# Attention of the first block: where the compressions and idle products stand, and when VectorE weighs the first kind's sums

## The chip, the cores and the metric

One core of a Trainium2 chip runs the whole kernel in one launch. The metric is the device time in microseconds, the median of several executions of the same program. A profiled execution gives the trace; it is one more execution with a time of its own.

## The reference

Two transformer blocks on 256 tokens of width 1024, batch 1, float32. The change lies in the first block's attention. There eight heads of width 64 attend in the "NSA" manner: to compressed keys, to selected blocks of 64 keys and to a window of 512; with 256 tokens and four blocks all blocks are selected, so the last two are causal attentions with keys and values of their own. Eight more heads ("DSA") attend to the 64 keys that an index score selects. The compressed keys are 15 per group, made from overlapping blocks of 32 tokens:

```
blocks = kv[:, blk] + pe[None, None, :, None, :]        # 15 blocks of 32 tokens x 64, two groups
flat   = blocks.transpose(0, 1, 3, 2, 4).reshape(B, n_cmp, G, CMP_LEN * dh)   # 2048 wide
return jax.nn.gelu(flat @ w1) @ w2                      # w1: 2048 x 128, w2: 128 x 64
...
o = g[..., 0:1] * o_cmp + g[..., 1:2] * o_slc + g[..., 2:3] * o_win
```

This is done for keys and for values. The outputs of the sixteen heads go through w_out, a residual and a feed-forward net of width 4096. The second block has other attentions and a layer that gathers 16 of 16384 experts for each token and head; it is not touched.

## The kernel before

Five engines run programs written out by hand, joined by semaphores. TensorE's first attention (`attention`, line 880) goes over 24 units: eight heads of each of three kinds, ("slc", h), ("win", h), ("dsa", h), in that order. A step i of its loop has four parts. `scores(i)` makes the scores of unit i for two blocks of 128 tokens, in bank 0 or 1, with a mask product behind each. `beside(i)` does other work of the block (`beside1`, line 1034). `turn(i-1)` transposes the probabilities of the unit before into bank 2 or 3; ahead of them come idle products, whose result nobody reads: a bf16 128x128 identity against 256 columns, `FILLED.get(i)` of them, overwritten by the transposes. In units 13, 15, 20, 23 and 24 (MOD_AT) eight products with one column follow for the modulation vector. `values(i-2)` multiplies the transposed probabilities with the values, into banks 4 and 5 for slc and dsa, 6 and 7 for win, and ends with a drain. "Unit i" in this text is step i of this loop.

What stands beside: in unit 12 the transposes ("kcT",) and ("vcT",) in banks 4 and 5, in 13 and 14 the two compressions (`compress`, line 987), in 16 the small second products ("kcmp",), ("vblk",), in 17 the compressed scores (15 columns each), in 20 their transposes, in 21 four 512-column instructions of ("Oc", tb), in 24 and 25 the memory transposes. A compression multiplies 16 blocks of the weight tile ("cmp1", which) with 45 columns of `kvT`, each as two instructions, and its drain gives the tile's slot in the ring of four back to SyncE.

VectorE's loop (line 2511) first takes the row maxima of unit i, then runs `after1(i - 2)` (line 2535; j = i there is the unit number): copies of kcT and vcT (`compress_copied`, units 12 and 13), rounds of the search for the 64 best keys (`key_round`, ROUNDS_AT), multiply-adds of the modulation's weight tiles (`weigh`, WEIGH_AT), and, in units 10 and 11, `coefficients` and `weighted`, which multiply the sums of the first kind in banks 5 and 4 with their weights and so free the banks. ScalarE does the exponentials and copies the transposed probabilities; its two `hidden` passes over the compressions stand in unit 15. SyncE loads the ring's tiles in a fixed order, each behind the release of the one four before. GpSimd weighs four other modulation tiles. Banks are given in a plan made in advance (`psum_plan`); TensorE's `begin` waits until the bank's user before was read.

Of the kernel before, what the change touches and what calls it, by code (L numbers as in the profile page):

```python
# [28 lines left out]
T = 256  # L29
# [126 lines left out]
def psum_plan():  # L156
# [86 lines left out]
    for h in range(1, PEER_HEADS):  # L243
# [9 lines left out]
            for i in WEIGH_UNITS}  # L253
ROUNDS_AT = {3: (0, 1), 4: (2, 3), 5: (4, 5), 6: (6,), 9: (7, 8), 10: (9, 10), 11: (11,), 12: (12,), 13: (13,),
             14: (14, 15)}
FILLED = {0: 6, 13: 18, 14: 18, 16: 10, 17: 14, **{i: 6 for i in (*range(7, 13), 15, *range(18, 25))}}
PAIR_GROUPS = ((0, 0), (5, 1), (1, 2), (6, 3), (4, 6))
BESIDE = {0: tuple((("L", n), (4, 5, 2, 3)[n]) for n in range(4)), 1: ((("in", 1, 0), 6), (("in", 1, 1), 7)),
          9: ((("pairT", 2), 6), (("pairT", 3), 7)), 12: ((("kcT",), 4), (("vcT",), 5)),
# [47 lines left out]
def build(nc, x_in, mem_in, pos_in, vec_in, ident_in, const_in, gain_in, w_in, uv_in, out):  # L307
    with ExitStack() as ctx:
# [409 lines left out]
        def _(pe):  # L718
# [13 lines left out]
            def arrived(*names):  # L732
                for name in names:
                    n = TILE_AT[name]
                    pe.wait_ge(loaded[n % RING], 16 * (n // RING + 1))
# [248 lines left out]
                        last = both_halves(ps, slice(g * T + tb * P, g * T + (tb + 1) * P), src[:, tb, a:a + HD])  # L984
                end(last, (which,))

            def compress(which):

                arrived(("cmp1", which, 0))
                pe.wait_ge(s_kv, which + 1)  # L990
                w1 = km(("cmp1", which, 0), P)
                ps = begin(("cmp", which))
                for m in range(16):
                    last = mm(ps[:, 0:45], w1[:, m, :], kvT[which][:, :, 2 * m:2 * m + 225:16],
                              start=(m == 0), stop=(m == 15))
                end(last, ("cmp", which))
                pe.drain().then_inc(w_used, 1)

            def index_scores(n):

# [9 lines left out]
            def compressed_scores():  # L1010

                out_ = [begin(("Sc", g)) for g in range(2)]
                for tb in range(TB):
                    for r in range(4):
                        c = (tb * 4 + r) * 16
                        for g in range(2):
                            rows = slice(g * HD, (g + 1) * HD)
                            last = mm(out_[g][:, c:c + N_CMP], pairT[rows, PAIR_QN + r, tokens(tb)],
                                      kcmpT[rows, 0:N_CMP])
                            if tb == 1 and r == 3:  # L1020
                                end(last, ("Sc", g))

            def memory_block(q):

                ps = begin(("memT", q))
                for tb in range(TB):
                    pe.wait_ge(s_xn, 2 + tb + 1)
                    for kk in range(2):
                        k = 2 * q + kk
                        last = nc.tensor.transpose(ps[:, kk * T + tb * P:kk * T + (tb + 1) * P],  # L1030
                                                   tmp[:, tb, k * P:(k + 1) * P], ident[:, :])
                end(last, ("memT", q))

            def beside1(i):
# [17 lines left out]
                if i == 12:  # L1052
                    compress_rows("kcT", rot, ROT_KC * HD)
                    compress_rows("vcT", plain, PL_VC)
                if i == 13 or i == 14:
                    compress(i - 13)
                if i == 15:
                    wait_read(pe, ("pairT", 2))
                    wait_read(pe, ("pairT", 3))
# [1079 lines left out]
        def _(dve):  # L2139
# [395 lines left out]
            def after1(i):  # L2535

                j = i + 2
                if j == 0:
                    low_parts(("in", 1, 0))
                if j == 1:  # L2540
                    wait_read(dve, ("in", 4, 0))
                    wait_read(dve, ("in", 4, 1))
                    for tb in range(TB):
                        link(ts(wsc[:, tb, :], plain[:, tb, PL_WI:PL_WI + 4], IDX_SCALE, None, ALU.mult))
                    index_sum(0)
                if j == 2:
                    index_sum(1)
                if j == 5:
                    low_parts(("in", 1, 1))
                if j == 7:  # L2550
                    rotated(1, 0)
                if j == 8:
                    rotated(1, 1)
                    nc.vector.memset(coef[:, 0:1], 0.0).then_inc(s_rot, 1)
                if j == 12 or j == 13:
                    compress_copied(j - 12)
                if j == 16:
                    compressed_values()
                if j == 19:
                    compressed_zeroed()  # L2560
                for r in ROUNDS_AT.get(i + 2, ()):
                    key_round(r)
                for name, kk in WEIGH_AT.get(i + 2, ()):
                    weigh(name, (kk,))
                if j == 17:
                    compressed_added()
                if i == 8:
                    coefficients("slc", 1)
                    weighted("slc", ("O", "slc", 1), 1, 0, False)
                if i == 9:  # L2570
                    weighted("slc", ("O", "slc", 0), 0, 0, False)
                if j == 22:
                    coefficients("cmp", 0)
                    weighted("cmp", ("Oc", 0), 0, 0, True)
                if j == 23:
                    weighted("cmp", ("Oc", 1), 1, 0, True)
                if i == 16:
                    coefficients("win", 2)
                    weighted("win", ("O", "win", 0), 0, 0, True)
                if i == 17:  # L2580
                    weighted("win", ("O", "win", 1), 1, 0, True)
# [569 lines left out]
```

## Time and profile before

| | us |
|---|---|
| median of 3 runs | 1314.93 |
| the three runs | 1314.93 to 1318.59 |
| profiled execution | 1318.1 |
| its span, first to last instruction | 1316.3 |
| TensorE busy in the span | 1151.4 (87%) |
| VectorE, ScalarE, GpSimd busy | 849.6, 481.4, 556.3 |
| first attention, units 12 to 23 | 134.18 to 208.29 |

Times in the trace count from the span's start. PE is TensorE, DVE VectorE, ACT ScalarE, POOL GpSimd, SP SyncE; L and a number is a line of the kernel.
### The profile page before, as it was taken

The numbers are of one execution on the slowest core, as the hardware profiler recorded it, in microseconds if no ns is written. First come the engines' busy times: TensorE is split into PE (matmuls) and PEld (weight loads), VectorE is DVE, ScalarE is ACT, GpSimd is POOL, SyncE is SP. The second block draws the span as 40 slices with busy tenths as digits, with TensorE's granted clock in tenths as the row PEclk, the third lists the DMA queues.
The fourth block names the chain that finished last, engine by engine and source line by source line (L and its number), as shares of the span: only waits on it lengthen the run. The fifth ranks groups of instructions, "written<-read, shape, count | busy, mean of one in ns | idle before, by whom it ended". The sixth has DMA issues, their size and how long they took to land.

```text
span 1316.3 us, 14185 instructions
## 1 busy us (share of the span) xinstructions
PE 1151.4 (87%) x4922; PEld 751.9 (57%) x4922; DVE 849.6 (65%) x1825; ACT 481.4 (37%) x1055; POOL 556.3 (42%) x479
## 2 busy tenths in 40 slices
PE   6889899899999989999968888878978889878787
PEld 3667777699978689877733343433434434333333
DVE  5777556555452378675796767767677666776554
ACT  3363133555644566665321222212221222221212
POOL 1457332476677545423433433333433334333330
PEclk8899887999999999999989998889989989888889
DMA  9533331644566443322499999999999999999994
GB/s 383 213 143 128 127 130 66 254 161 164 188 239 240 161 160 130 127 81 96 183 422 422 420 422 421 421 421 421 421 421 420 421 421 421 421 421 421 422 421 203
DMA packets 53464, 381.18 MB, mean 290 GB/s; under 512 B 6160, under 2 KB 6544, under 8 KB 7568
## 3 DMA queue, kind: packets, MB, share of 16 engines
q0 software_dynamic: 36864, 268.45, 49.1%
q1 hardware_dynamic: 15664, 111.00, 22.7%
q8 instruction: 39, 0.64, 0.2%
q10 hardware_dynamic: 864, 0.82, 0.2%
q14 instruction: 33, 0.27, 0.1%
HBM read 379.20 MB, written 1.05 MB: 289 GB/s over the span
## 4 chain that ended last, share of the span: by engine, by line
PE 47%; DMA 32%; DVE 13%; ACT 3%; issue 3%; POOL 1%; PEldq 1%; PEld 0%; SPq 0%; DVEq 0%; ACTq 0%
DMA arena<-uv_dram,arena 22%; PE bank L774 16%; PE bank L1548 11%; PE bank L738 7%; PE row_bank L774 7%; DMA ring<-uv_dram,arena 3%; PE row_bank L738 2%; DMA ada<-uv_dram,arena 2%; DMA memT<-uv_dram,arena 2%; DMA mix_rows<-uv_dram,arena 2%; DVE gain_rows_in L3017 2%; DVE arena L2349 1%; PE bank L1483 1%; PE bank L863 1%; POOL v_lo L2131 1%
## 5 line engine op out<-in xcount | busy, mean ns | idle before, releaser
L1548 PE MATMUL bank<-arena 128*128 128x512 f32 x684 | 339.1, 647 | 88.5 <-ACT arena L2059 88.1
L2131 POOL TENSOR_TENSOR v_lo<-ring,d_hi 128x512 fp32r<-128x512 f32 x189 | 269.8, 1442 | 285.6 <-ACT d_hi L1641 217.0
L1548 PEld LDWEIGHTS bank<-arena 128*128 128x128 f32 x684 | 138.6, 207 | 272.8 <-issue 162.6
L2121 POOL DMA_INDIRECT arena<-uv_dram,arena x171 | 161.9, 947 | 293.8 <-PE bank L1548 271.8
L1641 ACT CAST d_hi<-ring 128x512 fp32r<-128x512 f32 x200 | 120.7, 620 | 137.1 <-PE bank L774 79.9
L3017 DVE SCALAR_TENSOR_TENSOR gain_rows_in<-arena,row_bank 128x1024 f32<-128x1024 f32 x86 | 104.9, 1219 | 76.0 <-DMA arena<-uv_dram,arena 76.0
L2051 ACT ACTIVATE arena<-arena 128x4 f32<-128x4 f32 (+1 forms) x67 | 13.8, 205 | 376.4 <-DVE gain_rows_in L3017 374.8
L2211 DVE TENSOR_TENSOR v_lo<-ring,d_hi 128x512 fp32r<-128x512 f32 x63 | 59.0, 937 | 128.8 <-ACT d_hi L1641 119.6
L3017 DVE SCALAR_TENSOR_TENSOR arena<-arena,row_bank 128x1024 f32<-128x1024 f32 x85 | 103.6, 1219 | 47.9 <-DMA arena<-uv_dram,arena 47.9
L2059 ACT ACTIVATE arena<-ident,arena 128x128 f32<-128x128 f32 x256 | 82.0, 390 | 108.6 <-DVE arena L3024 108.3
L1548 PE MATMUL bank<-ring,arena 128*128 128x512 f32 x136 | 67.2, 637 | 11.3 <-ACT arena L2059 11.3
L738 PE MATMUL bank<-arena 128*128 128x128 f32 (+6 forms) x462 | 69.3, 300 | 3.4 <-issue 1.3
L738 PEld LDWEIGHTS bank<-arena 128*128 128x128 f32 (+1 forms) x462 | 58.8, 198 | 13.4 <-issue 8.7
L774 PE MATMUL bank<-hT_hi,d_hi 128*128 128x256 f32 x208 | 59.5, 286 | 2.1 <-DVE arena L2656 1.1
L774 PE MATMUL bank<-hT_lo,d_hi 128*128 128x256 f32 x208 | 58.8, 283 | 0.0
L774 PE MATMUL bank<-hT_hi,v_lo 128*128 128x256 f32 x208 | 58.8, 283 | 0.0
L774 PE MATMUL row_bank<-hT_hi,d_hi 128*128 128x256 f32 x192 | 55.6, 290 | 3.2 <-DVE hT_lo L2198 2.4
L774 PE MATMUL row_bank<-hT_hi,v_lo 128*128 128x256 f32 x192 | 55.0, 287 | 0.0
L774 PE MATMUL row_bank<-hT_lo,d_hi 128*128 128x256 f32 x192 | 55.0, 286 | 0.0
L1548 PEld LDWEIGHTS bank<-ring,arena 128*128 128x128 f32 x136 | 27.0, 202 | 47.1 <-issue 32.1
L2121 POOL DMA_INDIRECT ring<-uv_dram,arena x34 | 32.7, 961 | 47.6 <-PE bank L1548 46.6
L774 PE MATMUL bank<-d_hi,hT_hi 128*128 128x512 f32 (+1 forms) x128 | 49.9, 390 | 3.1 <-POOL v_lo L2131 2.0
(439 smaller groups left out, 2320.4 us busy)
## 6 DMA issues: line engine op xcount, KB each, us to landing
ring<-w_dram SPq DMA_DIRECT2D x93, 1024.0 KB, 4.8
arena<-w_dram SPq DMA_DIRECT2D x9, 1024.0 KB, 10.5
arena<-uv_dram,arena POOLq DMA_INDIRECT x171, 24.1
x<-x_dram SPq DMA_DIRECT2D x1, 1024.0 KB, 5.7
arena<-mem_dram SPq DMA_DIRECT2D x1, 1024.0 KB, 17.0
out_dram<-x SPq DMA_DIRECT2D x2, 512.0 KB, 5.1
arena<-const_dram SPq DMA_DIRECT2D x1, 868.0 KB, 17.5
ring<-uv_dram,arena POOLq DMA_INDIRECT x34, 23.8
```

What stands on the lines that cost most here:

```text
L738: return nc.tensor.matmul(out_, lhsT, rhs, start=start, stop=stop)
L774: last = nc.tensor.matmul(out_, l, m, start=start and part == 0, stop=stop and part == 2, skip_group_check=True)
L863: last = nc.tensor.matmul(ps[g * HD:(g + 1) * HD, :], vcol("c", 4 * half + kk).to_broadcast([P, HD]), w[:, kk, :], start=(half == 0 and kk ...
L1483: last = nc.tensor.matmul(ps[:, c * T:(c + 1) * T], w[:, k, c * P:(c + 1) * P], hT[:, k, :], start=(k == 0 and c == 0), stop=(k == KD - 1) ...
L1548: last = nc.tensor.matmul(acc[tb, c][:, :], diag[:, s % N_DIAG, :], expert_rows(s)[:, D + c * 512:D + (c + 1) * 512], start=False, stop=(s ...
L1641: nc.scalar.copy(d_hi[:, r, :], dense_quarter(d, r)).then_inc(s_dhi, 1)
L2051: nc.scalar.activation(acts[:, cols], dots[:, cols], ACT.Gelu).then_inc(s_gelu, 1)
L2059: nc.scalar.activation(diag[:, s % N_DIAG, :], ident[:, :], ACT.Copy, scale=coefs[:, s:s + 1]).then_inc(s_diag, 1)
L2121: nc.gpsimd.indirect_dma_start(expert_rows(s), None, uv_in, bass.IndirectOffsetOnAxis(ap=ids[:, s:s + 1], axis=0)).then_inc(s_got[s % ROWS ...
L2131: nc.gpsimd.tensor_tensor(v_lo[:, r, :], dense_quarter(d, r), d_hi[:, r, :], ALU.subtract).then_inc(s_dpl, 1)
L2211: tt(v_lo[:, 3, :], dense_quarter(d, 3), d_hi[:, 3, :], ALU.subtract).then_inc(s_dvl, 1)
L3017: stt(dotted[s % 2], expert_rows(s)[:, 0:D], 1.0, row_bank[:, :], ALU.mult, ALU.mult, accum_out=dots[:, s:s + 1]).then_inc(s_dot, 1)
```

## The change

The table of idle products becomes six in every unit from 7 to 24 (18 in units 13 and 14, 10 in 16 and 14 in 17 before). Two constants are new, and off: IDLE_BETWEEN would put an idle product behind each product of a compression or of the compressed scores, IDLE_LATE some ahead of the memory transposes. The first compression does products 0 to 10 in unit 13 and 11 to 15 in unit 14, the second 0 to 4 in unit 14 and 5 to 15 in unit 15. On VectorE the weighing of the first kind's sums moves ahead of the key rounds and multiply-adds of its unit, and token block 0 is done in unit 10, block 1 in unit 11, the other way round than before.

```diff
--- before.py
+++ after.py
@@ -253,7 +253,9 @@
             for i in WEIGH_UNITS}
 ROUNDS_AT = {3: (0, 1), 4: (2, 3), 5: (4, 5), 6: (6,), 9: (7, 8), 10: (9, 10), 11: (11,), 12: (12,), 13: (13,),
              14: (14, 15)}
-FILLED = {0: 6, 13: 18, 14: 18, 16: 10, 17: 14, **{i: 6 for i in (*range(7, 13), 15, *range(18, 25))}}
+FILLED = {0: 6, **{i: 6 for i in range(7, 25)}}
+IDLE_BETWEEN = False
+IDLE_LATE = 0
 PAIR_GROUPS = ((0, 0), (5, 1), (1, 2), (6, 3), (4, 6))
 BESIDE = {0: tuple((("L", n), (4, 5, 2, 3)[n]) for n in range(4)), 1: ((("in", 1, 0), 6), (("in", 1, 1), 7)),
           9: ((("pairT", 2), 6), (("pairT", 3), 7)), 12: ((("kcT",), 4), (("vcT",), 5)),
@@ -984,17 +986,27 @@
                         last = both_halves(ps, slice(g * T + tb * P, g * T + (tb + 1) * P), src[:, tb, a:a + HD])
                 end(last, (which,))
 
-            def compress(which):
-
-                arrived(("cmp1", which, 0))
-                pe.wait_ge(s_kv, which + 1)
+            def idle(ps):
+
+                nc.tensor.matmul(ps[:, T:2 * T], identb, ident[:, :].bitcast(BF16), start=True, stop=True,
+                                 skip_group_check=True)
+
+            def compress(which, ms):
+
+                if ms[0] == 0:
+                    arrived(("cmp1", which, 0))
+                    pe.wait_ge(s_kv, which + 1)
+                    begin(("cmp", which))
                 w1 = km(("cmp1", which, 0), P)
-                ps = begin(("cmp", which))
-                for m in range(16):
-                    last = mm(ps[:, 0:45], w1[:, m, :], kvT[which][:, :, 2 * m:2 * m + 225:16],
-                              start=(m == 0), stop=(m == 15))
-                end(last, ("cmp", which))
-                pe.drain().then_inc(w_used, 1)
+                ps = banks[PLAN[("cmp", which)][0]]
+                for m in ms:
+                    last = nc.tensor.matmul(ps[:, 0:45], w1[:, m, :], kvT[which][:, :, 2 * m:2 * m + 225:16],
+                                            start=(m == 0), stop=(m == 15), skip_group_check=True)
+                    if m == 15:
+                        end(last, ("cmp", which))
+                        pe.drain().then_inc(w_used, 1)
+                    elif IDLE_BETWEEN:
+                        idle(ps)
 
             def index_scores(n):
 
@@ -1015,14 +1027,19 @@
                         c = (tb * 4 + r) * 16
                         for g in range(2):
                             rows = slice(g * HD, (g + 1) * HD)
-                            last = mm(out_[g][:, c:c + N_CMP], pairT[rows, PAIR_QN + r, tokens(tb)],
-                                      kcmpT[rows, 0:N_CMP])
+                            last = nc.tensor.matmul(out_[g][:, c:c + N_CMP], pairT[rows, PAIR_QN + r, tokens(tb)],
+                                                    kcmpT[rows, 0:N_CMP], start=True, stop=True,
+                                                    skip_group_check=True)
                             if tb == 1 and r == 3:
                                 end(last, ("Sc", g))
+                        if IDLE_BETWEEN and not (tb == 1 and r == 3):
+                            idle(out_[0])
 
             def memory_block(q):
 
                 ps = begin(("memT", q))
+                for _ in range(IDLE_LATE):
+                    idle(ps)
                 for tb in range(TB):
                     pe.wait_ge(s_xn, 2 + tb + 1)
                     for kk in range(2):
@@ -1052,8 +1069,13 @@
                 if i == 12:
                     compress_rows("kcT", rot, ROT_KC * HD)
                     compress_rows("vcT", plain, PL_VC)
-                if i == 13 or i == 14:
-                    compress(i - 13)
+                if i == 13:
+                    compress(0, range(11))
+                if i == 14:
+                    compress(0, range(11, 16))
+                    compress(1, range(5))
+                if i == 15:
+                    compress(1, range(5, 16))
                 if i == 15:
                     wait_read(pe, ("pairT", 2))
                     wait_read(pe, ("pairT", 3))
@@ -2558,17 +2580,17 @@
                     compressed_values()
                 if j == 19:
                     compressed_zeroed()
+                if i == 8:
+                    coefficients("slc", 1)
+                    weighted("slc", ("O", "slc", 0), 0, 0, False)
+                if i == 9:
+                    weighted("slc", ("O", "slc", 1), 1, 0, False)
                 for r in ROUNDS_AT.get(i + 2, ()):
                     key_round(r)
                 for name, kk in WEIGH_AT.get(i + 2, ()):
                     weigh(name, (kk,))
                 if j == 17:
                     compressed_added()
-                if i == 8:
-                    coefficients("slc", 1)
-                    weighted("slc", ("O", "slc", 1), 1, 0, False)
-                if i == 9:
-                    weighted("slc", ("O", "slc", 0), 0, 0, False)
                 if j == 22:
                     coefficients("cmp", 0)
                     weighted("cmp", ("Oc", 0), 0, 0, True)
```

## Rows read from the trace of the kernel before

**Rows 1.** The page: span, and the chain that ended last, by engine
```profile
span 1316.3 us, 14185 instructions
...
PE 47%; DMA 32%; DVE 13%; ACT 3%; issue 3%; POOL 1%; PEldq 1%; PEld 0%; SPq 0%; DVEq 0%; ACTq 0%
```

**Rows 2.** Stages: us, busy of each engine, clock, DMA share, GB/s
```profile
134.18:208.29 74.11, 69.48 (x460) 54.77 (x461) 40.24 (x97) 21.05 (x72) 25.20 (x18) 0.84 0.34 129
208.29:222.90 14.61, 13.03 (x61) 11.71 (x62) 9.00 (x23) 4.11 (x12) 0.65 (x1) 0.55 0.18 72
...
660.00:1316.30 656.30, 540.23 (x1256) 247.46 (x1256) 449.08 (x1104) 157.90 (x406) 229.47 (x243) 0.92 0.99 410
```

**Rows 3.** Who waited for whom, TensorE, 90 to 218 us: total, times, longest
```profile
PE bank L738 <- DVE arena L2492: 3.1, 1, 3.1
```

**Rows 4.** VectorE in order of time, units 10 to 12: start, us
```profile
131.71 0.42 DVE L2476 MAX8 stat<-arena 128x8 f32<-128x256 f32 x1
...
134.46 0.25 DVE L2503 RECIPROCAL stat<-stat 128x16 f32<-128x16 f32 x1
...
134.96 0.69 DVE L2492 TENSOR_TENSOR arena<-bank,stat 128x512 f32<-128x512 f32 x1
...
137.99 0.69 DVE L2492 TENSOR_TENSOR arena<-bank,stat 128x512 f32<-128x512 f32 x1
138.71 0.62 DVE L2520 TENSOR_REDUCE stat<-row_bank 128x1 f32<-128x128 f32 x2
```

**Rows 5.** TensorE unit by unit (12, 13, ...): us, busy, clock, DMA share, GB/s
```profile
134.18:143.86 9.68, 6.48 (x54) 0.82 0.52 188
143.86:154.54 10.68, 10.49 (x74) 0.84 0.33 127
154.54:166.10 11.56, 11.38 (x65) 0.70 0.27 92
...
170.26:176.08 5.82, 5.74 (x32) 0.71 0.43 169
176.08:183.75 7.67, 7.56 (x61) 0.78 0.35 147
183.75:186.91 3.16, 3.08 (x21) 1.00 0.00 0
...
190.08:194.35 4.27, 4.19 (x31) 1.00 0.73 305
194.35:200.92 6.57, 6.49 (x25) 0.74 0.28 85
```

**Rows 6.** TensorE in short stretches within units 12, 13, 17, 21
```profile
138.73:141.50 2.77, 2.77 (x26) 0.50 0.94 293
145.13:148.30 3.17, 3.17 (x30) 1.00 0.02 8
...
149.22:151.70 2.48, 2.48 (x12) 0.50 0.45 152
...
177.49:179.05 1.56, 1.56 (x29) 1.00 0.81 336
179.55:182.50 2.95, 2.95 (x16) 0.50 0.00 0
196.20:199.50 3.30, 3.30 (x9) 0.50 0.16 20
```

**Rows 7.** TensorE in order of time, units 17 and 19
```profile
177.49 2.13 PE L738 MATMUL bank<-arena 64*128 64x15 f32 x32
...
188.23 0.82 PE L738 MATMUL bank<-ident,arena 128*128 128x256 bf16 x6
188.89 0.49 PE L903 MATMUL bank<-ident,arena 128*128 128x128 f32 x3
```

**Rows 8.** The same in unit 24, behind the fall of 209.9 us
```profile
210.16 1.49 PE L738 MATMUL bank<-ident,arena 128*128 128x256 bf16 x6
...
213.65 1.52 PE L738 MATMUL bank<-arena 128*128 128x64 f32 x6
```

## The prediction

> **What bounds the kernel now.** The page comes first: span 1316.3 us, and a chain of waits in which TensorE holds 47% and DMA 32% [rows 1]. The stages show where each rules: the expert stage from 660 us on moves 410 GB/s with the DMA queues 0.99 busy and is not touched; the first attention, 134 to 208 us, where every edit lies, has TensorE busy 69.5 of 74.1 us at a mean granted clock of 0.84, and the stretch after it runs at 0.55 [rows 2]. The list of who waited for whom shows one real wait of TensorE there: 3.1 us for a VectorE multiply of line 2492 [rows 3]. So in this stage time is TensorE's own work, one wait, and the clock. Units without extras take 3.16 us at a clock of 1.00; units 12 to 17 and 21 stand at 0.70 to 0.84 [rows 5]. The short stretches show two levels only, 1.00 (2.4 GHz) and 0.50 (1.2 GHz) [rows 6]. A unit's time is counted from one score pass to the next.
>
> **The wait in unit 12.** The transposes of ("kcT",) need bank 4, the sums of the first kind for token block 0. VectorE multiplies block 1 first (134.96) and block 0 one unit later (137.99) [rows 4]; the transposes start at 138.73 [rows 3, 6]. After the change coefficients and block 0 stand ahead of the rounds: 131.71, where the rounds began, plus 0.50 for the coefficients (134.46 to 134.96) and 0.69 for the multiply gives 132.9, long before TensorE asks at 134.18 + 1.27 = 135.45 (a score pass is 1.27 us: 143.86 to 145.13 [rows 5, 6]). 3.28 us of idling go. What is late next is bank 5: block 1 comes behind the reduction of unit 11, 136.2 + 0.7 = 136.9, and TensorE is at ("vcT",) some 0.9 us into the transposes, at 136.3: a new wait of 0.6. VectorE does the same work in both units, so its later reductions don't move; the key rounds of unit 10 come 1.2 us later, but their mask is read only in unit 16; the copy of kcT ends at 138.7 + 0.5 + 1.5 = 140.7 (reduction, and two copies estimated at the 0.69 of the multiply [rows 4]), and TensorE wants it at 139.8 + 1.27 = 141.1. Behind the idling the transposes ran at 0.50 [rows 6]: 2.8 us, half of which comes back, 1.4. Unit 12 becomes 9.68 - 3.28 - 1.4 + 0.6 = 5.6 and unit 13 starts at 139.8 instead of 143.86.
>
> **The idle products.** Thirty-six of 256 columns go: 12 in unit 13, 12 in 14, 4 in 16, 8 in 17. Six take 188.23 to 188.89 = 0.65 us at 2.4 GHz, 0.109 each; six take 210.16 to 211.44 = 1.28 at 1.2 GHz, 0.213 each (the transposes behind the first start at 188.89; those behind the second 1.28 later) [rows 7, 8]. They stood mostly at 0.50 [rows 6], so 5 to 7.6 us of TensorE's own time go.
>
> **The spreading.** The 64 instructions of 45 columns stay 64; the stretch of 3.17 us from 145.13 shows 30, the last mask and one just starting among them: 0.112 us each [rows 6]. Two drains before, two after, 0.3 us each: of the 4.09 us from 145.13 to the first idle product at 149.22, 29 products at 0.11 and 3 at 0.21 leave 0.27. 22, 20 and 22 now stand in units 13, 14 and 15. The second weight tile is given back a unit later; SyncE's next load into its slot feeds GpSimd's weighing of ("ada", 7, 1), read in unit 23, seven units on: nothing. If that cover were gone, unit 23's column products would wait for one load and four weighings. ScalarE's two hidden passes of unit 15 wait for the second compression about as long as its table load lasts: nothing, at most 1 us. Two constants that are off add no instruction.
>
> **Sum with the clock held at 2.4 GHz.** Plain unit 3.16; eight column products 0.89 (unit 20's 4.27 less 3.16, less two transposes at 0.11) [rows 5]. Unit 13: 3.16 + 22 x 0.112 + 0.89 = 6.5. Unit 14: 3.16 + 2.24 + 0.3 = 5.7. Unit 15: 3.16 + 2.46 + 0.3 + 0.89 = 6.8. Unit 16: 3.8 (0.6 of small products). Unit 17: 5.1 (score products of 15 columns, 2.13 from 177.49 on [rows 7], less what the low clock took). Units 18 to 20: 3.16 + 3.16 + 4.27. Unit 21: 6.57 less half of 3.30 = 4.9 [rows 5, 6]. Together 43.4, so unit 22 starts at 183.2 instead of 200.92: 17.7 us earlier.
>
> **The clock.** That sum doesn't stand, I think. Rows show what came before each fall: the idling of unit 12; 28 products of 45 columns (1.00 until 148.3, 0.50 from there); the 15-column scores of unit 17 (1.00 until 179.05, then 0.50); in unit 21 column products, values and a score pass (0.50 from 196.2) [rows 5, 6]. And what came before each rise: 12 to 18 idle products without a gap in 13 and 14, 10 and 14 in 16 and 17, the four-instruction 512-column run of unit 21. No row shows a rise behind a unit with only six idle products; the stretch from 208.29 on has six and small work, and lies at 0.55 for 14.6 us [rows 2, 8]. The change keeps every kind of work before which the clock fell and takes out the runs behind which it rose. Unit 13 now ends as unit 21 began, and unit 14 adds 20 thin products: I place the fall there, at about 148.4, and the next rise behind the 512-column products of unit 21, 181.2 on the schedule above. That is 32.8 us of work; pauses (a drain of 0.25 per unit, two of 0.3) are 2.4 of it, 30.4 are stretched. By how much: idle products double (0.65 to 1.28), and six value products, which with three transposes and the drain fit into 1.19 at 2.4 GHz (188.89 to 190.08), take 1.52 alone [rows 5, 7, 8]. A score pass is seen in no row at 0.50; it costs between 1.27 (nothing more) and 2.54. I take the doubling, as all forms seen double. So +30.4, and the net is -17.7 + 30.4 = +12.7. With score passes unstretched seven of them give back 8.9: +3.8. From 208 us to 223 the clock is at 0.55 already and the work doesn't change; the dense stages behind are TensorE's own, so the shift passes to the end. One fall more or less there is worth 1.7 either way.
>
> The profiled execution took 1318.1 us around its span of 1316.3, 3.2 above the median of 1314.93 (three runs, 1314.93 to 1318.59). 1318.1 + 12.7 = 1330.8 by it; by the median 1327.5, which I give.
>
> The Trainium skill ("TensorE: Matmul & The Clock Gate", section "Why this matters for your kernels") advises leaving no idle gap between bursts so that the clock stays up. By that rule the change, which removes the gap and adds none, would hold 2.4 GHz; the trace disagrees, since the clock fell at 148.3 and 179.05 within busy stretches [rows 6].
>
> **Rivals.**
> A, earlier fall: unit 13's thin products already bring it down, at 141.6. 6.6 us more are stretched: +19, 1334. For it: unit 13 is where the fall was before. Against: twelve transposes and idle products stand close before them now.
> B, late fall: the spread products are diluted enough by idle products and transposes, which is what they get in three units, and the clock falls only at the 15-column scores of unit 17, about 165.9. Then 15.3 - 1.1 = 14.2 are stretched: -3.5, 1311.4. For it: units 13 to 15 hold 22 thin products for every nine full ones, against 32 before them in one run. Against: the column products beside.
> C, six are enough: clock falls five times and rises after each as before, 1.65 each (3.30 us at 0.50): -17.7 + 8.3 = -9.4, 1305.5. Against: units 13 and 14 needed 12 idle products to rise.
> D, only idling brings the clock down: -17.7, 1297. It is the skill's rule as a mechanism; rows 6 speak against it.
> E, VectorE stays the one awaited: the wait moves to bank 5 whole and the fall with it; within 3 us of before.
>
> **Chances.** Forecast 0.45, its own range 1318 to 1332; A 0.20; B 0.13; C 0.12; D 0.05; E 0.05. The point of decision between the signs is where the clock falls for good: before unit 17 it is slower. A change of 0.3% (4 us) is what a measurement of this kernel can tell. Slower: forecast, A and 0.01 of E = 0.66. Faster: D, 0.10 of C, 0.07 of B = 0.22. Within: 0.12. Range 1307 to 1337: it leaves out D, half of C, and little above A.
>
> **What would show it.** Wait: TensorE's wait for line 2492 before ("kcT",) gone, one under 1 us before ("vcT",), unit 13 starting near 139.8. Idle products: 108 instead of 144. Clock: 0.50 from unit 14 through unit 20 without a break, plain units 18 and 19 at 6 us instead of 3.16; at 3.16 the forecast is wrong. Score pass: 2.54 at 0.50. Unit 22 starting near 213.6. Expert stage as long as before. Wrong by more than 4 us if the clock rises again before unit 21.

## The result: 0.4% faster where 1% slower was forecast

Over 20 executions each the changed kernel has a median of 1314.18 us (1300.32 to 1321.33) and the kernel before 1316.47 us (1314.07 to 1319.88); the ratio is 0.9961, with a 95% interval of 0.9944 to 0.9977. The changed kernel's slowest execution lies over 1.5% above its fastest, is taken as a slow one and is left out of the ratio. By the ratio the kernels are 5.1 us apart, by their means 4.6 (1312.2 against 1316.8), by their medians 2.3: five executions of the changed kernel at 1309.1 or less pull its mean. The forecast was 1327.5 us, +12.6 against a median of 1314.93. The scatter is a result too: 21 us for the changed kernel (18.5 without the slow one), 6 for the one before. Over its 20 executions time and mean granted clock are tied with a correlation of -0.91: 1300.3 us at a clock of 0.949, 1321.3 at 0.933.

Profiled execution: 1314.55 us around a span of 1312.7, against 1318.1 and 1316.3. The page's head and its line of the chain by engine are those of [rows 1] but for 3.6 us and 73 instructions (the 36 idle products and their 36 weight loads are 72 of them):

```profile
span 1312.7 us, 14112 instructions
...
PE 47%; DMA 32%; DVE 13%; ACT 3%; issue 3%; POOL 1%; PEldq 1%; PEld 0%; SPq 0%; DVEq 0%; ACTq 0%
```

TensorE unit by unit, the answer to [rows 5]: us, busy, granted clock, DMA share, GB/s. The first line is unit 12, the last but one units 22 and 23, the last the tail up to the first product of the output projection.

```profile
133.08:139.27 6.19, 5.26 (x54) 1.00 0.10 13
139.27:145.73 6.46, 6.38 (x51) 1.00 0.77 316
145.73:155.07 9.34, 9.00 (x42) 0.57 0.29 112
155.07:167.56 12.49, 12.00 (x52) 0.50 0.26 85
167.56:174.15 6.59, 6.51 (x28) 0.50 0.72 280
174.15:183.47 9.32, 9.21 (x53) 0.50 0.07 30
183.47:188.67 5.20, 5.12 (x21) 0.57 0.02 8
188.67:191.84 3.17, 3.08 (x22) 1.00 0.95 380
191.84:196.11 4.27, 4.19 (x31) 1.00 0.48 201
196.11:200.99 4.88, 4.80 (x25) 1.00 0.11 13
200.99:208.37 7.38, 7.06 (x51) 1.00 0.34 135
208.37:219.00 10.63, 7.42 (x62) 1.00 0.27 99
```

The reader is to see three things. Units 12 and 13 take 12.7 us where they took 20.4. Units 14 to 17, all but their first 1.3 us, run at half clock and take 37.7 where they took 29.2 with 24 idle products more. Units 12 to 21 together are 1.2 us longer than before (67.9 against 66.7), and since this execution was 1.1 us early when it came to unit 12, both stand level at unit 22, 201.0 and 200.9 us. What makes the 3.6 us stands behind it, a tail at a clock of 1.00 that takes 10.6 us where the 14.6 of [rows 2] ran at 0.55.

The same stretch of TensorE in order of time, around the fall and the rise (start, us):

```profile
147.00 2.31 PE L1003 MATMUL bank<-arena,ring 128*128 128x45 f32 x10
149.56 2.33 PE L1003 MATMUL bank<-arena,ring 128*128 128x45 f32 x10 [0.26 <-issue]
151.70 1.47 PE L740 MATMUL bank<-ident,arena 128*128 128x256 bf16 x6
...
183.47 2.48 PE L740 MATMUL row_bank<-arena 64*128 64x128 f32 x6
185.75 1.49 PE L740 MATMUL bank<-ident,arena 128*128 128x256 bf16 x6
187.03 0.85 PE L905 MATMUL bank<-ident,arena 128*128 128x128 f32 x3
187.67 0.92 PE L740 MATMUL bank<-arena 128*128 128x64 f32 x6
```

Ten instructions of the compression last 2.31 us here; the same ten last 1.28 in an execution whose clock stayed up (the run with two idle products in units 18 and 19, below). So the clock fell as they began. Unit 18's six idle products take 1.28 (185.75 to 187.03), and its value products take 0.92, between the 0.78 of full and the 1.38 of half clock (181.99): during them it rose.

The wait that the VectorE part aims at, TensorE's list of who waited for whom (total, times, longest), the answer to [rows 3]:

```profile
PE bank L740 <- DVE arena L2514: 0.8, 1, 0.8
```

It is the new one, ahead of the second set of transposes. On VectorE, in order of time, the coefficients and block 0 are done before the rounds begin, and block 1 right behind the next reduction, as a comparison with [rows 4] shows:

```profile
130.62 0.24 DVE L2525 RECIPROCAL stat<-stat 128x16 f32<-128x16 f32 x1
...
131.63 0.69 DVE L2514 TENSOR_TENSOR arena<-bank,stat 128x512 f32<-128x512 f32 x1
...
135.65 0.68 DVE L2514 TENSOR_TENSOR arena<-bank,stat 128x512 f32<-128x512 f32 x1
```

### The profile page after: what moved, and what is told of

Same layout as the page of the kernel before. It is cut to its first block, busy times and chain, and to the rows that moved or that the text cites. A ratio compares the mean times of both kernels' runs of the same rounds, so it can differ in the third digit from the quotient of the medians.

```text
span 1312.7 us, 14112 instructions
## 1 busy us (share of the span) xinstructions
PE 1141.5 (87%) x4886; PEld 748.2 (57%) x4886; DVE 851.0 (65%) x1825; ACT 481.4 (37%) x1055; POOL 556.0 (42%) x479
## 4 chain that ended last, share of the span: by engine, by line
PE 47%; DMA 32%; DVE 13%; ACT 3%; issue 3%; POOL 1%; PEldq 1%; PEld 0%; SPq 0%; DVEq 0%; ACTq 0%
DMA arena<-uv_dram,arena 20%; PE bank L776 16%; PE bank L1570 10%; PE row_bank L776 7%; PE bank L740 6%; DMA ring<-uv_dram,arena 6%; PE row_bank L740 3%; DMA ada<-uv_dram,arena 2%; DMA memT<-uv_dram,arena 2%; DMA mix_rows<-uv_dram,arena 2%; DVE gain_rows_in L3039 2%; DVE arena L2371 1%; PE bank L1505 1%; PE bank L1003 1%; PE bank L865 1%
## 5 line engine op out<-in xcount | busy, mean ns | idle before, releaser
L1570 PE MATMUL bank<-arena 128*128 128x512 f32 x684 | 334.3, 640 | 90.6 <-ACT arena L2081 90.1
L740 PE MATMUL bank<-arena 128*128 128x128 f32 (+5 forms) x430 | 67.0, 302 | 3.4 <-issue 1.3
L1505 PE MATMUL bank<-hT,ring 128*128 128x256 f32 x224 | 52.4, 379 | 0.0
```

Of the source, the lines that this page charges most:

```text
L740: return nc.tensor.matmul(out_, lhsT, rhs, start=start, stop=stop)
L1505: last = nc.tensor.matmul(ps[:, c * T:(c + 1) * T], w[:, k, c * P:(c + 1) * P], hT[:, k, :], start=(k == 0 and c == 0), stop=(k == KD - 1) ...
L1570: last = nc.tensor.matmul(acc[tb, c][:, :], diag[:, s % N_DIAG, :], expert_rows(s)[:, D + c * 512:D + (c + 1) * 512], start=False, stop=(s ...
```

## The experiments

The parts one by one came first, then the steps on the clock. Edits are to the changed kernel unless it is said that they are to the one before; for those, the changed file was taken with its other parts set back, and the edit is printed as it stands against the kernel before. In all of them the theory is that TensorE's granted clock sets what an edit is worth, its rival that only the products and waits themselves count.

### The parts alone

The kernel before with only VectorE's part:

```diff
+                if i == 8:
+                    coefficients("slc", 1)
+                    weighted("slc", ("O", "slc", 0), 0, 0, False)
+                if i == 9:
+                    weighted("slc", ("O", "slc", 1), 1, 0, False)
                 for r in ROUNDS_AT.get(i + 2, ()):
...
-                if i == 8:
-                    coefficients("slc", 1)
-                    weighted("slc", ("O", "slc", 1), 1, 0, False)
-                if i == 9:
-                    weighted("slc", ("O", "slc", 0), 0, 0, False)
```

> The kernel before with only VectorE's part: sums of the first kind weighed ahead of the rounds, block 0 first. Clock theory (TensorE's granted clock falls behind idling and behind runs of thin products, rises behind runs of idle or 512-column products, and this decides): the wait of 3.3 us becomes 0.8, and the fall behind it, 1.4 us, goes too: 4 us faster than before, 0.997. Rival (only TensorE's products and waits count, the clock's levels are chance that evens out): 2.4 us faster, 0.998.

Measured: 1315.09 us, ratio 0.9976 (0.9962 to 0.9991), 3.2 us by the ratio. The interval holds both the 4 us of the theory and the 2.4 of the rival, so the time does not decide between them. In its profile the wait is 0.8 us too, and the fall behind the idling is gone: unit 12 runs at 1.00 and the first fall comes in unit 13.

The kernel before with only the idle products cut:

```diff
-FILLED = {0: 6, 13: 18, 14: 18, 16: 10, 17: 14, **{i: 6 for i in (*range(7, 13), 15, *range(18, 25))}}
+FILLED = {0: 6, **{i: 6 for i in range(7, 25)}}
```

> The kernel before with only the idle products cut to six in units 13, 14, 16 and 17. Clock theory: the compressions still bring the clock down in units 13 and 14 and no long run brings it back, so it stays at 0.50 through unit 17 at least, mostly to unit 21: 36 idle products (5 to 7 us) saved, 18 to 30 us of work stretched against 12 before: 5 to 15 us slower. Rival: 4 to 7 us faster.

Measured: 1331.55 us, ratio 1.0089 (1.0062 to 1.0116), 12 us slower by the ratio, 14 by the medians. Its TensorE unit by unit, the lines being units 14, 17, 18, 19 and 20:

```profile
155.40:168.00 12.60, 12.42 (x53) 0.50 0.18 62
...
182.00:191.30 9.30, 9.22 (x53) 0.50 0.16 64
191.30:197.00 5.70, 5.59 (x22) 0.50 0.14 29
197.00:202.60 5.60, 5.57 (x21) 0.50 0.82 347
202.60:209.10 6.50, 6.37 (x32) 0.63 0.00 0
```

Plain units 18 and 19 take 5.7 and 5.6 us at half clock, with the six idle products of the change in each. The clock is at 0.50 from unit 13 to unit 20, rises there at 207.2 and falls again under the 512-column products of unit 21. This is nearly the course that the forecast described, in another kernel. The rival, faster by 4 to 7, falls.

The kernel before with only the compressions spread (11 products of the first in unit 13; 5 and 5 in 14; 11 of the second in 15):

```diff
-                if i == 13 or i == 14:
-                    compress(i - 13)
+                if i == 13:
+                    compress(0, range(11))
+                if i == 14:
+                    compress(0, range(11, 16))
+                    compress(1, range(5))
+                if i == 15:
+                    compress(1, range(5, 16))
```

> The kernel before with only the compressions spread over units 13 to 15, idle products 18, 18, 6, 10, 14 as before. Clock theory: thin products stand next to denser work, one or two falls of the three from 148 to 165 us go, 1.7 us each: 1 to 4 us faster. Rival: no change, since the same instructions run.

Measured: 1318.68 us, ratio 1.0001 (0.9986 to 1.0017). No change: here the rival is right. Its clock in units 12 to 14 was 0.68 on the mean, not better than the 0.78 of [rows 5].

VectorE's part and the spreading together, with the idle products of before:

```diff
-FILLED = {0: 6, **{i: 6 for i in range(7, 25)}}
+FILLED = {0: 6, 13: 18, 14: 18, 16: 10, 17: 14, **{i: 6 for i in (*range(7, 13), 15, *range(18, 25))}}
```

> The changed kernel with the idle products of before (18, 18, 6, 10, 14 in units 13 to 17). Clock theory: the wait and the fall behind it are gone, and each later fall is followed by a rise: 6 to 12 us faster than before, and 4 to 10 faster than the changed kernel in spite of 36 products more. Rival: 2.4 us faster than before and 4 us slower than the changed kernel.

Measured: 1313.82 us, ratio 0.9977 (0.9961 to 0.9993). That is VectorE's part alone, and level with the changed kernel. The clock theory expected 6 to 12 us and was wrong by half and more; its profile has 17 us at 0.50 from 171.5 in unit 17 to 188.4 in unit 19, though unit 17 holds 14 idle products. The rise came two units later, behind six.

What follows from the four: the cut to six costs 12 us with the compressions whole, and nothing (0.9977 against 0.9961, on the side of a gain) with them spread and the wait gone. The parts don't add up: -3, +12 and 0 make +9, and the change is -5 by the ratio.

### Is the rise in unit 18 the six idle products' doing?

```diff
-FILLED = {0: 6, **{i: 6 for i in range(7, 25)}}
+FILLED = {0: 6, **{i: 6 for i in range(7, 25)}, 18: 2, 19: 2}
```

> The changed kernel with two idle products instead of six in units 18 and 19. Question: did the rise at 188.0 us in unit 18, which the forecast had three units later, come from its six idle products, and is it what made the changed kernel no slower? Theory: yes; without them the clock stays at 0.50 to the 512-column products of unit 21, 3 units at some 5.5 us instead of 3.2 to 4.3, less 8 idle products: 6 to 11 us slower than the changed kernel, 4 to 9 slower than before. Rival (the clock rises when the thin products have passed, whatever stands there): 0.9 us faster than the changed kernel.

Measured: 1312.17 us (1307.70 to 1321.33), ratio 0.9986 (0.9963 to 1.001). Against the change's 0.9961 that is about 3 us slower by the ratios but with intervals that overlap, and the median is 2 us lower. Inconclusive; neither the 6 to 11 us nor the 0.9 are shown. The profile tells why, TensorE for units 12 to 15, 16 and 17, 18 and 19, 20 and 21:

```profile
133.30:158.80 25.50, 23.65 (x197) 1.00 0.40 150
158.80:170.60 11.80, 11.63 (x80) 0.72 0.55 215
170.60:180.20 9.60, 9.45 (x34) 0.50 0.51 184
180.20:193.10 12.90, 12.70 (x57) 0.70 0.22 72
```

Up to unit 17 TensorE's program is the changed kernel's, instruction for instruction, and here the clock did not fall in units 13 to 15 at all. So the program doesn't settle the fall. Units 18 and 19 with two idle products each did run at half clock throughout. But the clock rose twice here behind no more than six idle products, at 164.0 (0.99 over the 3.3 us from there) and at 184.3 in unit 20, ahead of the 512-column products for which the theory had it wait.

### Long runs where the low clock costs

```diff
-FILLED = {0: 6, **{i: 6 for i in range(7, 25)}}
+FILLED = {0: 6, **{i: 6 for i in range(7, 25)}, 15: 18, 17: 14}
```

> The changed kernel with the long runs put where the low clock begins to cost: 18 idle products in unit 15 and 14 in unit 17. Theory (runs of a dozen or more bring the clock back): it rises in unit 15 or 16 and again in 17 or 18; 15 to 20 us less at 0.50 than the 41 of the changed kernel, against 20 products more, 2 to 4 us: 4 to 8 us faster than the changed kernel. Rival (only the number of products counts): 3 us slower.

Measured: 1310.61 us (1299.72 to 1320.73), ratio 0.9948 (0.9928 to 0.9967), 1.7 us better than the changed kernel by the ratios, with intervals that overlap, so a gain is not shown. It is less than the 4 to 8 expected, and the rival's 3 us slower is not seen either. The profiled execution is the best of all, 1299.72 us, since its clock fell for one short stretch only, in unit 17 (0.59 from 166.0 to 169.3). It never fell in units 13 to 16, where its program is the changed kernel's up to the long run of unit 15; so this trace doesn't show that the run of unit 15 brings the clock back. Lines: units 12 to 14, 15 to 17, 18 to 21:

```profile
132.40:150.90 18.50, 17.12 (x146) 1.00 0.40 150
150.90:170.70 19.80, 19.12 (x152) 0.91 0.48 181
170.70:186.10 15.40, 15.12 (x98) 1.00 0.42 146
```

Units 12 to 21 take 53.7 us. The prediction's schedule at 2.4 GHz had 49.0 (5.6 + 43.4); add 0.6 for unit 12, 2.2 for twenty idle products and 1.7 for the one fall and it is 53.5. The working of the full-speed sum is thus borne out.

### Idle products between the thin ones

```diff
-IDLE_BETWEEN = False
+IDLE_BETWEEN = True
```

> The changed kernel with its constant IDLE_BETWEEN on: one idle product behind each product of a compression and behind each pair of compressed scores, some 37 more. Theory (a thin run is what brings the clock down): diluted, units 13 to 15 stay at 1.00 in most executions; 4 us more of products, up to 15 us of stretching less; 0 to 10 us faster than the changed kernel, with a wide scatter. Rival: 4 us slower.

The idle products open a group in the bank in which the compression sums, so this kernel's compressed keys and values are not the reference's; only its time is read. Measured: 1309.52 us, ratio 0.9939 (0.9919 to 0.9959), 3 us better than the changed kernel by the ratios in spite of 37 products more, though the intervals overlap a little, and against the rival's 4 us slower. The wide scatter that was expected isn't there: 6 us over six executions. Units 12 to 15 stand at 1.00 in its profile, the clock fell among the 15-column scores of unit 17, and it stayed down to 191.5 in unit 20, nearly as in rival B of the prediction. Its plain units 18 and 19 took 5.7 us each at 0.50, with six idle products in each.

### The tail

The kernel before with four idle products ahead of each block of memory transposes (the constant is the changed file's):

```diff
-IDLE_LATE = 0
+IDLE_LATE = 4
```

> The kernel before with four idle products ahead of each of the four blocks of memory transposes in units 24 and 25. Question: was the half clock from 209.9 to 222.9 us of the kernel before, absent in the profile of the changed one, worth the 4 us by which the two differ behind unit 22? Theory: the tail is held at 1.00 in most executions: 2 to 4 us faster than before. Rival (the tail waits for VectorE and ScalarE anyway): 0 to 2 us slower, for 16 products more.

Measured: 1315.61 us (1313.82 to 1317.11), ratio 0.9995 (0.9984 to 1.0007): nothing gained on the whole. Its profile does show the tail at 1.00, and from unit 22 to the output projection it takes 19.1 us, 2.9 less than before:

```profile
200.90:220.00 19.10, 16.12 (x128) 1.00 0.30 107
```

That the idle products hold it up is not shown, though. The tail's other instructions are the same in all kernels here, and over all 17 traces of this study its time goes with the clock in unit 21. In seven traces the clock fell under the 512-column products of unit 21 (they last 3.1 to 3.4 us instead of 1.88), and the tail took 22.0 to 22.1 us in four of them, 19.7 in three. In nine it didn't fall there and no product was added, and the tail took 18.0 in eight and 19.5 in one. This run's own profile is the seventeenth, and its unit 21 had no fall either. The median says that the tail can't be down in most executions that are only timed, or that the sixteen products eat the gain.

### More traces of the changed kernel and of the one before

The changed kernel was profiled three times more; these are its second, third and fourth trace.

> The changed kernel once more, as a look. Question: is the course of TensorE's clock in the first attention the same in each execution? Theory (the program doesn't fix where the clock falls and rises; executions part ways in units 13 to 18): the low stretch begins and ends elsewhere than 147.0 and 188.0, and the time follows the time spent at 0.50, up to 10 us between looks. Rival (it is fixed by the program): 41 us at 0.50 again, and 1314 us within 1.

> The same kernel, a third look, with the same expectations: by the theory another course and up to 10 us of difference, by the rival 41 us at 0.50 from unit 14 to unit 18.

> The same kernel, a fourth look: by the theory the low stretches of all looks together show in how many executions the clock stays down from unit 14 on (the forecast's 0.45 and 0.20 said two in three) and where it rises; by the rival again 41 us.

Measured: 1312.32, 1315.15 and 1313.50 us. The third and fourth repeat the first: the clock falls in unit 14 and rises in unit 18. The second parts ways: its units 14 to 17, 146.5 to 178.7, take 32.2 us at 0.63, and its tail had a fall. First the second trace, lines for units 12 and 13, then 14, 15, 16 and 17 one by one, 18 to 21, the rest; then the fourth, units 14 to 17 and unit 18:

```profile
133.80:146.50 12.70, 11.66 (x105) 1.00 0.44 167
146.48:155.32 8.84, 8.50 (x41) 0.61 0.32 119
155.32:165.41 10.09, 9.60 (x51) 0.64 0.27 106
165.41:172.00 6.59, 6.51 (x27) 0.51 0.71 275
172.00:178.69 6.69, 6.58 (x54) 0.75 0.11 47
178.70:194.20 15.50, 15.18 (x99) 1.00 0.41 144
194.20:213.70 19.50, 15.98 (x111) 0.91 0.27 102
```

```profile
144.70:182.50 37.80, 36.68 (x172) 0.52 0.30 112
182.50:187.70 5.20, 5.12 (x21) 0.57 0.11 13
```

In the second trace the clock fell three times, at 147.9, at 158 and at 175.2, and rose each time behind six idle products: at 154.3 in unit 14, at 171.9 at the end of unit 16 and at 178.6 at the end of unit 17. So a rise behind six idle products is possible even in units with thin products.

In all four the clock fell in unit 14. The rival (one fixed course) holds for three of them, and falls by the fourth. And the second trace is only 1 to 3 us faster in the end though it reached the output projection at 213.7, 4 to 6 us ahead. It still was 5.3 us ahead of the first when the products of the expert stage began (661.1 us against 666.4) and 5.2 when the last 32 products of the kernel began (1288.8 against 1294.0). These took 17.0 us instead of 14.0, since the clock was down for their first 6 us. The first trace, then the second:

```profile
1293.90:1308.10 14.20, 14.00 (x32) 1.00 0.12 50
1288.70:1305.90 17.20, 17.00 (x32) 0.82 0.10 41
```

So the lead passed through the expert stage whole, and the clock at the kernel's end took 3 us of it back. From the output projection to the end the 17 traces take 1092.7 to 1097.7 us, 15 of them 1092.7 to 1095.1. So two single executions that differ by 2 us need not differ in the first attention at all.

> The kernel before once more, as a look. Question: is its course of the clock, with seven stretches at 0.50 from unit 12 to 21 and one from 209.9 to 222.9, the usual one? Theory (at unit 22 before and changed kernel are level on average, and the rest of the difference is whether the clock is down behind unit 23): the executions near 1314 have the tail at 1.00, those near 1318 at 0.50. Rival: the tail is at 0.50 in all of them and the 4 us scatter lies in units 12 to 21.

> The same kernel before, a third look, with the same expectations: theory, tail at 1.00 if the time is near 1314 and at 0.50 if near 1318; rival, tail at 0.50 in either.

Measured: 1320.20 and 1318.61 us. The stretch behind unit 21 has 0.70 both times, with the tail's 13 us at half clock, as in [rows 2]; it takes 22.0 and 22.1 us. The first of the two:

```profile
203.10:225.10 22.00, 20.07 (x112) 0.70 0.17 69
```

Both executions lie above the median, so the question whether those near 1314 have the tail at full clock stays open. In the profiled executions as they are, the tail from unit 22 on takes 22.0, 22.0 and 22.1 us in the kernel before and 18.0, 19.5, 18.0 and 18.0 in the changed one, and unit 22 begins at 200.9, 203.1 and 200.1 against 201.0, 194.2, 201.6 and 200.0. On average 2 us of difference lie ahead of unit 22 and 3.6 behind it. The medians of the timed executions differ by 2.3 only; the three profiled executions of the kernel before (1318.1, 1320.2, 1318.6) all lie above its median.

### Runs long enough in units 13 to 16

```diff
-FILLED = {0: 6, **{i: 6 for i in range(7, 25)}}
+FILLED = {0: 6, **{i: 6 for i in range(7, 25)}, 13: 12, 14: 18, 15: 18, 16: 24, 18: 9}
```

> The changed kernel with 12, 18, 18 and 24 idle products in units 13 to 16 and 9 in unit 18: 51 more, 5.6 us at 2.4 GHz. Theory (thin products among long runs leave the clock up, and where it falls it comes back within a unit): 8 to 12 us less for stretched work on average, so 3 to 8 us faster than the changed kernel, with the narrow scatter of the kernel before. Rival (number of products): 6 us slower than the changed kernel.

Measured: 1304.14 us (1302.67 to 1306.01), ratio 0.9902 (0.9882 to 0.9922). This beats both kernels: 1% against the one before, 0.6% against the changed one by the ratios, with a scatter of 3 us instead of 21, and with 51 idle products more (six executions, though, against twenty). In its profile (units 12 and 13, then 14, 15, 16 and 17, 18 to 21, and the rest) only unit 14 has a fall:

```profile
133.80:147.10 13.30, 12.29 (x110) 1.00 0.42 160
147.10:155.90 8.80, 8.45 (x54) 0.81 0.36 121
155.90:164.20 8.30, 7.84 (x63) 1.00 0.36 126
164.20:175.10 10.90, 10.69 (x98) 1.00 0.52 195
175.10:190.90 15.80, 15.49 (x101) 1.00 0.39 138
190.90:208.90 18.00, 14.46 (x111) 1.00 0.30 114
```

The low stretch lies within the 18 idle products of unit 14 (3.79 us from 151.05 instead of the 2.13 of the 18 in unit 15), so here a long run did bring the clock back.

With these runs, the compressions whole again in units 13 and 14:

```diff
-                if i == 13:
-                    compress(0, range(11))
...
+                if i == 13 or i == 14:
+                    compress(i - 13, range(16))
```

> The kernel of long runs (12, 18, 18, 24, 6, 9 idle products in units 13 to 18, VectorE's part as in the change) with the compressions whole again in units 13 and 14. Question: does the spreading give anything once the runs are long? Theory (a thin run of 4 us brings the clock down, one of 2.5 us beside long runs mostly doesn't): one or two falls more, 1.7 us each and their idle products at half speed, 3 to 6 us slower than with the spreading. Rival (the runs alone do it): equal within 1 us.

Measured: 1311.90 us (1307.05 to 1316.11), ratio 0.9962 (0.9948 to 0.9976), 8 us slower than with the spreading, the theory's side and more than its 3 to 6. Its second line here is unit 13, the third unit 14:

```profile
131.90:138.00 6.10, 5.21 (x53) 1.00 0.10 13
138.00:150.60 12.60, 12.40 (x67) 0.64 0.64 245
150.60:165.80 15.20, 14.99 (x66) 0.51 0.19 70
```

In unit 13 the run of twelve idle products went by at half clock (2.74 us from 144.29) and did not bring the clock back; the eighteen of unit 14 did. So the spreading, worth nothing by itself, is worth 8 us beside long runs.

## Why the prediction was wrong

The reading of what bounds the stage was right: over 20 executions most of the scatter in time goes with the granted clock (-0.91), and the number of idle products moved the time against their own cost: 51 more made the changed kernel 0.6% faster, 36 fewer made the kernel before 0.9% slower.

- **The wait in unit 12**: 3.3 us to 0.6 was said, 0.8 is left. Unit 12 took 6.2 instead of 5.6, 0.2 of that by the wait, and the clock stayed at 1.00 behind it, as said.
- **Idle products and thin products at full speed**: unit 13 took 6.46 (6.5 said), unit 20 4.27, unit 21 4.88 (4.9 said). The best profiled execution gives the full-speed schedule to 0.2 us.
- **The spreading costs nothing itself**: confirmed (1.0001). That the move makes TensorE wait nowhere for GpSimd, SyncE or ScalarE is confirmed too: TensorE's list shows no other wait in units 13 to 21.
- **The fall in unit 14**: said for 148.4, seen at 147.0, and in unit 14 in all four traces of the changed kernel. It is not certain, though: two other runs have the same instructions up to there (long runs in units 15 and 17; two idle products in 18 and 19), and in neither did the clock fall in unit 14.
- **What half clock costs**: a factor of two. Seen: six idle products 1.28, values 1.38 to 1.52; the score pass, open between 1.27 and 2.54, took 2.17 to 2.41 (155.07 to 157.24, 174.15 to 176.56). Slightly less than taken.
- **The step that failed: "the next rise behind the 512-column products of unit 21".** The argument was that no row showed a rise behind a unit with only six idle products. But [rows 6] has one: unit 12, whose transposes and six idle products run at 0.50 to 141.50, and in the trace the clock is at 1.00 from 141.8 on, still within them (the line below). Of plain units at half clock the rows of before held none, so they could not show what such a unit does. Three of four traces show the rise in unit 18, the first unit without thin products or column products. From there units 18 to 21 took 5.2 + 3.2 + 4.3 + 4.9 = 17.5 us, where half clock to the end of the 512-column products gives 6.1 + 6.1 + 8.3 + 7.9 = 28.4: 10.9 us of the miss. Four other runs had plain or nearly plain units at half clock throughout: 18 and 19 with the cut alone, with idle products between the thin ones, and with two idle products in each; 18 with VectorE's part and the spreading. So a plain unit can raise the clock and needn't. Rival C, "six are enough", had 1305.5 and thought of a rise after each fall. The second trace of the changed kernel went that way, with fewer falls and longer ones; the one late rise of the other three neither it nor the forecast had.
- **The tail**: "at 0.55 already and the work doesn't change" was taken as no difference, one fall more or less at 1.7. In the profiled pair it is 4.0 us (22.0 against 18.0), since the fall at 209.9 has no counterpart. That two profiled executions differ there is shown; that the change causes it is not.
- **A row misread**: "units 12 to 17 and 21 stand at 0.70 to 0.84" takes in unit 15, which ran at 1.00 in 4.16 us. Its term in the sum, 3.16 + 0.89 and the spread products, doesn't rest on that.
- **Balance**: the forecast had +12.7 in the profiled execution and -3.6 was measured, 16.3 apart: 10.9 for the rise, 4.0 for the tail, 1.1 by which the changed kernel's trace is early before any edit acts (133.08 against 134.18), and 1.2 for units 14 to 17 (37.7 instead of the 38.9 that the forecast's own terms give), less 0.6 for unit 12 and 0.3 behind the output projection. By the medians the miss is 13.3 us (1314.18 against 1327.5).

The rise in unit 12 of the kernel before, whose 38 transposes and idle products run from 138.73 to 142.67:

```profile
141.80:142.10 0.30, 0.30 (x7) 1.00 0.97 410
```

Rival D, only idling brings the clock down, had 0.05. It doesn't hold: the clock fell at 147.0 in a stretch with TensorE busy 9.0 of 9.3 us, behind products of 45 columns, and in all four traces. The advice of the Trainium skill ("TensorE: Matmul & The Clock Gate", section "Why this matters for your kernels") to leave no idle gap between bursts is borne out by unit 12, where the fall went with the idling; it isn't the whole of what keeps the clock up here.

What stays open: what decides in which unit the clock comes back. Units 18 of the changed kernel and of the one with the cut alone are the same instructions; the first rose there in three of four traces, the second ran through 18 and 19 at half clock in its one trace. And what the unprofiled executions of the kernel before do in the tail.

## What to carry to other kernels

Where TensorE is the bound and its work is a chain of thin products, price an edit by what it does to the granted clock, and price it as a spread over executions: removing 4 to 7 us of idle products cost 12 us in one setting and nothing in another, and adding 51 gave 8. An absence in a trace ("no row shows a rise behind six") is to be checked against every unit, and it is no evidence where the trace never had the state to show it. And parts of a change that touch the clock are to be tried together, since alone they gave -3, +12 and 0, and together -5.

## What was not expected of the hardware

The same instruction stream took different clocks in different executions: units 13 to 15 at 1.00 in one run and at half from 147.0 in another, with starts of units up to 13 equal to 0.3 us. The long-run kernel spread only 3 us over six executions, the changed one 21 us over twenty. And the clock can take back a lead far from the edit: the last 32 products of the kernel took 14.0 us in one execution and 17.0 in another.
